# Three groups of tiles instead of two, with the output projection moved into the branch merge and a rewritten expert selection

## The chip, the core and the metric

The kernel is one program on one core of a Trainium2 chip. The metric is the device time of one execution in microseconds (us), less being better. The engines named below are TensorE (PE, its weight loads PEld), VectorE (DVE), ScalarE (ACT), GpSimd (POOL) and SyncE (SP). SP issues nearly all plain transfers, POOL the indirect ones (gathers).

## The reference, cut to what matters

One step of a one-layer decoder on 1024 prompt tokens and 8 samples, all in float32, width 1024:

```python
n = rmsnorm(x, norm1_w)
qa, ka, va, qb, fb, ib, gb, ga, gbr = split(n @ w_in)       # one projection, 5632 columns
oa = diff_post(diff_attn(qa, ka, va))                       # 4 heads; a sample also reads 512 cached keys
ob = hgrn_post(hgrn(qb, fb, ib), gb)                        # 4 heads, a recurrent 128x128 state each
h = x + (sigmoid(ga) * (oa @ w_branch_a) + sigmoid(gbr) * (ob @ w_branch_b)) @ w_out
n2 = rmsnorm(h, norm2_w)
q = (n2 @ w_query).reshape(t, 8, 2, 64)                     # 8 heads, two halves
s = einsum('thcd,hcnd->thcn', q, sub_keys)                  # 128 keys a half
s1, i1 = top_k(s[:, :, 0], 16); s2, i2 = top_k(s[:, :, 1], 16)
cs, ci = top_k(s1[..., :, None] + s2[..., None, :], 16)     # the best 16 of 256 pairs
e1, e2 = i1[ci // 16], i2[ci % 16]; idx = e1 * 128 + e2     # 16384 experts
w = softmax(cs)
y = rmsnorm(h + sum(w * gelu(n2 . expert_u[idx]) * expert_v[idx]), norm_f_w)
```

## The kernel before, in words

The 1032 tokens are 9 tiles: tiles 0 to 7 hold 128 prompt tokens each, tile 8 the 8 samples. The program is a row of stages; between two stages every engine meets at a barrier, so a stage lasts as long as its slowest engine, and a queue of transfers that an engine owns is drained too.

`GROUPS` cuts the tiles into group a (tiles 0 to 3) and group b (tiles 4 to 8). After `normalise` each group goes through `project` (16 blocks of 128 columns with the weights held and the tokens moving, then three blocks of 512 columns by tile), `attend_prompt`, in the last group `attend_sample`, `hgrn`, `hgrn_out`, `merge` (the two gated branches, 8 blocks of 128 columns, `mt` written to memory) and `fronts`. `fronts` takes one tile after the other: output projection, sum, second norm, query product, scores, selection of 16 experts in each of 8 heads. Every group loads all weights again.

The experts are evaluated in two ways. Tiles 0 to 4 (`GATHERED`) gather: a tile has 128 slots (8 heads by 16), and for one slot POOL gathers 128 rows of 8 KB (u and v of an expert for each token, 1.05 MB), DVE takes the dot product with u and later adds v with its weight, and ACT makes the coefficient between them. The class `Side` does this beside the stages of group b and after: `SHARES` says how many slots a stage takes and of how many tiles; in a stage the slots are handed out in equal steps on ACT and DVE (`side.act(k, total)`, `side.dve(k, total)`), and an engine passes such a step only when its slots are done. The ring holds 8 slots, and POOL runs 6 ahead:

```python
to = min(self.open * SLOTS, self.due(done, total) + RING - self.LAG)
```

Tiles 5 to 7 (`DENSE`) are done in the stage `dense`, against all experts: 128 blocks, each with 512 KB of u and 512 KB of v, and every eighth block 1.5 MB of weights that the stage `spread` has written to `wd`. All slots that are still open (640 in all) are shared out evenly over these 128 blocks. In a block SP issues, in this order on one queue:

```python
sp.dma_start(us[j % 3], io["ut"][j])
if j % WB == 0: sp.dma_start(ws[k % 2], io["wd"][...])
sp.dma_start(vs[j % 3], io["vd"][j])
```

The trace shows a float32 matmul as two records.

Of the kernel before, what the change touches and what calls it, by code (L numbers as in the profile page):

```python
# [16 lines left out]
P = 128  # L17
# [7 lines left out]
H = 4  # L25
# [22 lines left out]
GROUPS = ((0, 4), (4, NT))  # L48
# [7 lines left out]
ENTRIES = 2  # L56

# [280 lines left out]
def project(nc, top, io, c, g, side):  # L338
# [3 lines left out]
    with ExitStack() as st:  # L342
# [4 lines left out]
        wn = [m.sb(f"wn{u}", [P, KD, 512]) for u in range(1 if g.lo else 2)]  # L347
# [949 lines left out]
def merge(nc, top, io, c, g, side):  # L1297


    NSL = len(g.slices)  # L1300
    with ExitStack() as st:
        m, banks = Region(c["arena"], c["free"]), Banks(nc, st)

        w_out = None if g.lo else m.sb("w_out", [P, KD, D])


        low = Region(c["arena"]) if g.lo else m
        empty = Region(c["arena"], 2 * H * T + g.hi * H * DV) if g.lo and not g.sampled else m
# [15 lines left out]
        m_saved = [top.sem(f"m_saved{u}") for u in range(2)]  # L1324
        w_out_landed = top.sem("m_w_out_landed")
        chain = top.sem("m_chain")
        block = st.enter_context(nc.Block())

        @block.sync
        def _(sp):  # L1330
# [4 lines left out]
            for k in range(KD):  # L1335
# [3 lines left out]
                sp.dma_start(wg[u][0][:], io["w_t"][CGA + k]).then_inc(w_landed[u], 16)  # L1339
                sp.dma_start(wg[u][1][:], io["w_t"][CGB + k]).then_inc(w_landed[u], 16)  # L1340
                sp.dma_start(wb[u][0][:], io["wa"][k]).then_inc(w_landed[u], 16)
                sp.dma_start(wb[u][1][:], io["wb"][k]).then_inc(w_landed[u], 16)
                if k >= 1:
                    sp.wait_ge(sums_done, NSL * k)
                    sp.dma_start(io["mt"][k - 1][:, tok], mt[(k - 1) % 2][:]).then_inc(m_saved[(k - 1) % 2], 16)
# [61 lines left out]
class Nothing:  # L1407
# [7 lines left out]
    def stage(self, build):  # L1415
        pass
# [950 lines left out]
```

## Time and profile before

| | |
|---|---|
| median of 3 runs | 4350.61 us (4340.58 to 4355.84) |
| the profiled execution, its own time | 4364.11 us |
| its span in the trace | 4362.4 us |
| busy: PE / DVE / ACT / POOL | 3033.5 / 2654.2 / 976.6 / 1012.8 us |
| moved by the queues | 1047.10 MB, mean 240 GB/s |
| of it by gathers (software queue) | 704.82 MB |
| slots worked before `dense` / from there on | 250 / 390 of 640 |

The page is to be read by stage: the shares over the whole span mix stages with different limits. Stage limits are seen at the barriers, where all engines stop.

### The profile page before, as it was taken

To read this page: it belongs to the slowest core of one execution; us is meant where nothing else is said; L and a number is where in the kernel's file an instruction comes from. 1 tells how busy PE (TensorE), PEld (TensorE's weight loads), DVE (VectorE), ACT (ScalarE), POOL (GpSimd) and SP (SyncE) were. 2 spreads that over 40 slices of the span, in tenths; PEclk is the share of its full clock that TensorE was granted. 3 is DMA by queue.
4 is the path that set the end of the run, shared out by engine and by line. 5 is a ranking of instruction groups with operands and counts; after the bars stand their busy time and mean duration, and the time that the engine had idled before them with its cause. 6 is when DMAs were issued, how large, how long until landed. Compare 5 with 4: busy or idle time off the path is not lost. (4 is left out here: it accounts for less than half of the span.)

```text
span 4362.4 us, 29544 instructions
## 1 busy us (share of the span) xinstructions
PE 3033.5 (70%) x9270; PEld 1625.7 (37%) x9270; DVE 2654.2 (61%) x4913; ACT 976.6 (22%) x2346; POOL 1012.8 (23%) x746
## 2 busy tenths in 40 slices
PE   6974596629755443478465155798888888989987
PEld 3432243317323211167231154344444444444443
DVE  1044213975469758658399897466656666666657
ACT  1035200101126216324011143111111111111111
POOL 0000000003333452134000022233333333333332
PEclk9977798869877567589787587799999999999998
DMA  5201322129767566489431255789999999999996
GB/s 180 89 29 33 138 89 96 34 97 351 283 233 254 201 221 231 168 314 410 168 111 67 69 218 218 297 342 369 370 369 361 347 372 356 362 376 374 380 355 268
DMA packets 241516, 1047.10 MB, mean 240 GB/s; under 512 B 24944, under 2 KB 80240, under 8 KB 153792
## 3 DMA queue, kind: packets, MB, share of 16 engines
q0 software_dynamic: 99872, 704.82, 42.4%
q1 hardware_dynamic: 141488, 340.39, 20.7%
q8 instruction: 74, 1.21, 0.1%
q14 instruction: 82, 0.67, 0.0%
HBM read 975.61 MB, written 69.52 MB: 240 GB/s over the span
## 5 line engine op out<-in xcount | busy, mean ns | idle before, releaser
L1492 POOL DMA_INDIRECT arena<-in_experts,arena x640 | 918.7, 1435 | 2308.8 <-DVE arena L1535 2278.4
L1535 DVE SCALAR_TENSOR_TENSOR arena<-arena 128x1024 f32<-128x1024 f32 x640 | 820.6, 1282 | 125.7 <-ACT arena L1513 125.5
L2155 PE MATMUL d_s_ps<-arena 128*128 128x384 f32 x2048 | 743.1, 517 | 193.7 <-DMA arena<-in_ut 193.1
L1571 DVE CUSTOM_DVE_ANT_0 arena<-arena 128x1024 f32<-128x1024 f32 x640 | 781.5, 1221 | 34.4 <-DMA arena<-in_experts,arena 33.7
L2164 PE MATMUL d_acc<-arena 128*128 128x512 f32 x1536 | 679.5, 592 | 0.0
L2155 PEld LDWEIGHTS d_s_ps<-arena 128*128 128x128 f32 x2048 | 403.2, 201 | 553.2 <-DMA arena<-in_ut 254.7
L2208 DVE TENSOR_TENSOR arena<-arena 128x384 f32<-128x384 f32 x128 | 71.7, 561 | 585.8 <-ACT arena L2186 395.0
L2164 PEld LDWEIGHTS d_acc<-arena 128*128 128x128 f32 x1536 | 291.4, 190 | 341.2 <-issue 307.0
L1511 ACT ACTIVATE arena<-arena 128x1 f32<-128x1 f32 x640 | 129.5, 202 | 1200.6 <-DVE arena L1571 1200.0
L1467 POOL DMA_DIRECT2D arena<-records_scratch x5 | 3.0, 606 | 950.4 <-POOLq L159 950.4
L1513 ACT ACTIVATE arena<-arena 128x1 f32<-128x1 f32 x640 | 188.4, 294 | 21.0
L1685 PE MATMUL b_f_a_ps<-arena 128*128 128x512 f32 (+1 forms) x320 | 152.9, 639 | 52.1 <-DMA new<-in_norm 44.3
L1938 PE MATMUL w_w_ps<-arena 128*128 128x128 f32 x768 | 117.5, 325 | 93.7 <-DVE arena L1977 93.7
L471 PE MATMUL ptb<-arena 128*128 128x260 f32 x512 | 117.6, 390 | 87.4 <-DMA arena<-in_w_t 87.3
L2186 ACT ACTIVATE arena<-d_s_ps 128x384 f32<-128x384 f32 x128 | 62.9, 492 | 465.2 <-PE d_s_ps L2155 465.2
L639 DVE TENSOR_TENSOR a_sc<-a_sc,cmask 128x128 f32<-128x128 f32 x32 | 7.9, 294 | 240.8 <-PE a_sc L543 240.8
L1938 PEld LDWEIGHTS w_w_ps<-arena 128*128 128x128 f32 x768 | 112.9, 238 | 98.5 <-DVE arena L1977 98.5
L1367 PE MATMUL b_mg_ps<-arena 128*128 128x260 f32 x512 | 123.6, 397 | 36.1 <-DMA arena<-in_wb 36.1
L1685 PE MATMUL a_f_a_ps<-arena 128*128 128x512 f32 x256 | 123.8, 644 | 21.8 <-DMA new<-in_norm 13.9
L471 PEld LDWEIGHTS ptb<-arena 128*128 128x128 f32 x512 | 98.5, 194 | 106.3 <-issue 87.0
L1367 PE MATMUL a_mg_ps<-arena 128*128 128x512 f32 x256 | 114.2, 599 | 24.2 <-DMA arena<-in_wb 24.2
L483 PE MATMUL pnb<-arena 128*128 128x512 f32 (+1 forms) x240 | 109.0, 615 | 25.2 <-DMA arena<-in_w_n 25.2
(374 smaller groups left out, 3450.5 us busy)
## 6 DMA issues: line engine op xcount, KB each, us to landing
arena<-in_ut SPq DMA_DIRECT2D x128, 512.0 KB
arena<-in_vd SPq DMA_DIRECT2D x128, 512.0 KB, 8.0
arena<-in_w_t SPq DMA_DIRECT2D x64, 512.0 KB, 4.2
wd_scratch<-arena SPq DMA_DIRECT2D x12, 2048.0 KB, 8.2
arena<-wd_scratch SPq DMA_DIRECT2D x16, 1536.0 KB, 26.0
arena<-in_w_n SPq DMA_DIRECT2D x6, 2048.0 KB, 13.4
arena<-in_experts,arena POOLq DMA_INDIRECT x648, 9.5
arena<-in_w_out SPq DMA_DIRECT2D x2, 4096.0 KB, 13.0
```

Source lines behind the costliest of these rows:

```text
L471: last = nc.tensor.matmul(pt[u][s][:, 0:n], wt[u][:, d, :], xnt[:, d, a:a + n], start=(d == 0), stop=(d == KD - 1))
L483: last = nc.tensor.matmul(out[0:rows(t), :], xnt[:, d, a:a + rows(t)], wn[u][:, d, :], start=(d == 0), stop=(d == KD - 1))
L1367: nc.tensor.matmul(g_ps[q % 2][x][:, 0:n], wg[u][x][:, d, :], xnt[:, d, t0:t0 + n], start=(d == 0), stop=(d == KD - 1))
L1492: pool.indirect_dma_start(out=c["ring"][:, s0 % RING, :], out_offset=None, in_=self.io["experts"], in_offset=bass.IndirectOffsetOnAxis(ap= ...
L1511: act.activation(c["dots"][:, r], c["dots"][:, r], ACT.Gelu).then_inc(self.gel_ready, 1)
L1513: act.activation(c["coef"][:, r], c["dots"][:, r], ACT.Copy, scale=self.entry(i)["w"][:, s0:s0 + 1]).then_inc(self.coef_ready, 1)
L1535: dve.scalar_tensor_tensor(out=h, in0=c["ring"][:, r, D:2 * D], scalar=c["coef"][:, r:r + 1], in1=h, op0=ALU.mult, op1=ALU.add).then_inc(s ...
L1571: dve.tensor_tensor_reduce(out=u, in0=u, in1=self.entry(i)["n2"], scale=1.0, scalar=0.0, op0=ALU.mult, op1=ALU.add, accum_out=c["dots"][:, ...
L1685: last = nc.tensor.matmul(a_ps[0:R, n * 512:(n + 1) * 512], lhs[:, k, 0:R], rhs[:, k, n * 512:(n + 1) * 512], start=(k == 0), stop=(k == K ...
L1938: last = nc.tensor.matmul(w_ps[f % 4][:, k % 4, :], e1[n % 2][:, k, :], e2[n % 2][:, k, :], start=True, stop=True)
L2155: last = nc.tensor.matmul(s_ps[j % 2][:, 0:DN], us[j % 3][:, k, :], n2t[:, :, k, :], start=(k == 0), stop=(k == KD - 1))
L2164: last = nc.tensor.matmul(acc[x][:, n * 512:(n + 1) * 512], a[j % 3][:, x * P:(x + 1) * P], vs[j % 3][:, n * 512:(n + 1) * 512], start=(j ...
```

## The change

- `GROUPS` becomes tiles 0 to 2 (a), 3 and 4 (b), 5 to 8 (c). The gathered tiles are then all routed by the end of group b. The slots start beside group b, at the end of group a; `SHARES` is by group and stage: 146 slots beside group b, 198 beside group c, 26 in `spread` and `sample_experts`, the rest in `dense`.
- `merge` keeps `mt` on the chip and goes on, after its 8 blocks, with the output projection of all tiles of the group, the sum with x and the second norm. Of its 11 side steps 8 lie behind the blocks, two more slots' worth of steps ahead of the sum, one at the end.
- `fronts` becomes `route`: queries by head with the weights held and the tokens moving, scores and the two top-16 lists head by head for all tiles, then tile by tile the pairs.
- Pairs: of the 16 by 16 sums only 64 are formed (`corners`), those that can be among the best 16.
- The keys of a chosen pair are found by halving: ACT copies the 16 candidates to every slot, and four predicated copies on DVE halve them.
- `project` has two buffers for its 512-column weights in every group.

```diff
-GROUPS = ((0, 4), (4, NT))
+GROUPS = ((0, 3), (3, 5), (5, NT))
+CAND = 64
...
-        wn = [m.sb(f"wn{u}", [P, KD, 512]) for u in range(1 if g.lo else 2)]
+        wn = [m.sb(f"wn{u}", [P, KD, 512]) for u in range(2)]
...
+        steps = NSL * KD + 3
...
+            for j in range(KD):
+                if j in (0, 2):
+                    sp.wait_ge(slice_done, NSL * (KD - 1 + j // 2))
+                if j >= 4:
+                    sp.wait_ge(out_done, j - 3)
+                sp.dma_start(w_out[j % 4], io["w_out"][:, j, :]).then_inc(w_out_landed[j % 4], 16)
...
+            pe.wait_ge(sums_done, NSL * KD)
+            for j in range(KD):
+                pe.wait_ge(w_out_landed[j % 4], 16 * (j // 4 + 1))
+                for n, t, R, cols in tiles:
+                    for x in range(2):
+                        last = nc.tensor.matmul(acc[n][0:R, x, :], mt[:, j, cols],
+                                                w_out[j % 4][:, x * 512:(x + 1) * 512],
+                                                start=(j == 0), stop=(j == KD - 1))
+                    if j == KD - 1:
+                        last.then_inc(h_done, 1)
+                if j < KD - 1:
+                    last.then_inc(out_done, 1)
+            for n, t, R, cols in tiles:
+                pe.wait_ge(n2_ready, n + 1)
+                for k in range(KD):
+                    last = nc.tensor.transpose(t_ps[n][:, k, 0:R], hn[n][0:R, 1, k * P:(k + 1) * P], ident[0:R, 0:R])
+                last.then_inc(n2_turned, 1)
...
-                    side.dve(q + 1, NSL * KD)
+                    side.dve(q + 1, steps)
+            side.dve(steps - 1, steps)
...
+            add(*tiles[0])
+            for n, t, R, cols in tiles:
+                if n + 1 < NG:
+                    add(*tiles[n + 1])
+                dve.wait_ge(sq_done, n + 1)
+                v.tensor_scalar(sm[0:R, n, 1:2], sm[0:R, n, 0:1], 1.0 / D, EPS, ALU.mult, ALU.add).then_inc(ms_ready, 1)
+                dve.wait_ge(rms_ready, n + 1)
+                link(v.reciprocal(sm[0:R, n, 1:2], sm[0:R, n, 1:2]))
+                v.scalar_tensor_tensor(out=hn[n][0:R, 1, :], in0=hn[n][0:R, 0, :], scalar=sm[0:R, n, 1:2],
+                                       in1=norm2[0:R, :], op0=ALU.mult, op1=ALU.mult).then_inc(n2_ready, 1)
+            side.dve(steps, steps)
...
-def fronts(nc, top, io, c, g, side, low):
+def route(nc, top, io, c, g, side):
+    corners = [(0, 0, 1, 16), (16, 1, 3, 8), (40, 4, 4, 4), (56, 8, 8, 1)]
+        steps = HP + 4 * NG
...
+            def query(h):
+                pe.wait_ge(w_q_landed[h % 2], 16 * (h // 2 + 1))
                 for k in range(KD):
+                    last = nc.tensor.matmul(q_ps[h % 2][:, 0:g.n], w_q[h % 2][:, k, :], n2t[:, k, :],
+                                            start=(k == 0), stop=(k == KD - 1))
+                last.then_inc(q_done, 1)
...
+            query(0)
+            query(1)
+            pe.wait_ge(keys_landed, 16)
+            for h in range(HP):
+                scores(h)
+                if h + 2 < HP:
+                    query(h + 2)
...
+                for x in range(2):
+                    nc.scalar.copy(picks[x][0:R].rearrange("p (h s) k -> p h s k", h=HP),
+                                   bcast(i16f[0:R, :, x, :], [R, HP, TOPK, TOPK], 2)).then_inc(picks_ready, 1)
...
+            for h in range(HP):
+                dve.wait_ge(s_done, h + 1)
...
+                side.dve(h + 1, steps)
...
+                for k in range(4):
+                    link.wait()
+                    for x, bits in enumerate((bit1, bit2)):
+                        left = TOPK >> k + 1
+                        pairs = picks[x][0:R].rearrange("p s (a b) -> p s a b", a=left)
+                        link.mark(v.copy_predicated(pairs[:, :, :, 0], bcast(bits[k][0:R], [R, SLOTS, left], 2),
+                                                    pairs[:, :, :, 1 << k]))
...
-SHARES = {project: (64, 4, False), attend_prompt: (40, 4, False), attend_sample: (16, 4, False), hgrn: (30, 4, False),
-          hgrn_out: (4, 4, False), merge: (60, 4, False), fronts: (16, 4, False), spread: (16, 5, False),
-          sample_experts: (4, 5, False), dense: (640, 5, True)}
+SHARES = {("b_", project): (46, 3, False), ("b_", attend_prompt): (16, 3, False), ("b_", hgrn): (18, 3, False),
+          ("b_", hgrn_out): (4, 3, False), ("b_", merge): (52, 3, False), ("b_", route): (10, 3, False),
+          ("c_", project): (56, 5, False), ("c_", attend_prompt): (24, 5, False),
+          ("c_", attend_sample): (18, 5, False), ("c_", hgrn): (24, 5, False), ("c_", hgrn_out): (10, 5, False),
+          ("c_", merge): (54, 5, False), ("c_", route): (12, 5, False), ("c_", spread): (20, 5, False),
+          ("c_", sample_experts): (6, 5, False), ("c_", dense): (640, 5, True)}
```

What the change moves is seen at three places. The first is POOL in the stage `dense`: each row is a run of gathers (`in_experts`), a store of a finished tile (`y`) or the load of a tile's records. Before:

```order
L1492 DMA arena<-in_experts,arena 128x2048 x40
L1474 DMA y<-arena 128x1024
L1492 DMA arena<-in_experts,arena 128x2048 x24
L1467 DMA arena<-records_scratch 128x2304
L1492 DMA arena<-in_experts,arena 128x2048 x104
L1474 DMA y<-arena 128x1024
L1492 DMA arena<-in_experts,arena 128x2048 x24
L1467 DMA arena<-records_scratch 128x2304
L1492 DMA arena<-in_experts,arena 128x2048 x104
L1474 DMA y<-arena 128x1024
L1492 DMA arena<-in_experts,arena 128x2048 x88
L1474 DMA y<-arena 128x1024
```

In the changed kernel, the same stage:

```order
L1579 DMA arena<-in_experts,arena 128x2048 x48
L1561 DMA y<-arena 128x1024
L1579 DMA arena<-in_experts,arena 128x2048 x24
L1554 DMA arena<-records_scratch 128x2304
L1579 DMA arena<-in_experts,arena 128x2048 x104
L1561 DMA y<-arena 128x1024
L1579 DMA arena<-in_experts,arena 128x2048 x88
L1561 DMA y<-arena 128x1024
```

Before, 384 gathers stood in `dense`; now 264 do, and 120 have moved into earlier stages.

The second place is PE in group a, from the last merge block on. Before (`a_mg_ps` gates, `a_mb_ps` branches, `a_f_a_ps` the two products of 1024 columns, `a_f_t_ps` transposes, `a_f_s_ps` scores):

```order
L1370 MATMUL a_mb_ps<-arena 128x512 x4
L1301 UNCONDITIONAL_BRANCH
L1680 UNCONDITIONAL_BRANCH
L1685 MATMUL a_f_a_ps<-arena 128x512 x16
L1695 MATMUL a_f_t_ps<-ident,arena 128x128 x8
L1685 MATMUL a_f_a_ps<-arena 128x512 x16
L1702 MATMUL a_f_t_ps<-ident,arena 128x128 x8
L1711 MATMUL a_f_s_ps<-arena 128x128 x16
L1685 MATMUL a_f_a_ps<-arena 128x512 x16
```

In the changed kernel (`a_m_ps` holds the merge and the output projection, `a_r_q_ps` queries, `a_r_s_ps` scores):

```order
L1408 MATMUL a_m_ps<-arena 128x384 x4
L1416 MATMUL a_m_ps<-arena 128x512 x48
L1426 MATMUL a_m_ps<-ident,arena 128x128 x24
L1308 UNCONDITIONAL_BRANCH
L1743 UNCONDITIONAL_BRANCH
L1748 MATMUL a_r_q_ps<-arena 128x384 x16
L1759 MATMUL a_r_s_ps<-arena 128x128 x6
L1748 MATMUL a_r_q_ps<-arena 128x384 x8
```

The output projection of a tile stood between the scores of two tiles, beside the selection on DVE; now that of all tiles stands in one piece, ahead of every score.

The third place is DVE at the end of one tile's selection. Before (the rows after the pairs' top 16):

```order
L1810 TENSOR_TENSOR arena<-arena 128x128
L1818 TENSOR_SCALAR arena<-arena 128x128
L1821 CAST arena<-arena 128x128
L1822 TENSOR_TENSOR arena<-arena,iota 128x2048
L1824 TENSOR_TENSOR arena<-arena 128x2048
L1825 TENSOR_REDUCE arena<-arena 128x128
```

In the changed kernel (the same place):

```order
L1859 TENSOR_TENSOR arena<-arena 128x128
L1862 TENSOR_SCALAR arena<-arena 128x128
L1863 TENSOR_SCALAR arena<-arena 128x128
L1865 TENSOR_SCALAR arena<-arena 128x128 x4
L1867 TENSOR_SCALAR arena<-arena 128x128
L1868 SCALAR_TENSOR_TENSOR arena<-arena 128x128
L1870 SCALAR_TENSOR_TENSOR arena<-arena 128x128
L1873 SCALAR_TENSOR_TENSOR arena<-arena 128x128 x4
L1877 TENSOR_SCALAR arena<-arena 128x128 x4
L1886 COPY_PREDICATED arena<-arena 128x1024 x2
L1886 COPY_PREDICATED arena<-arena 128x512 x2
L1886 COPY_PREDICATED arena<-arena 128x256 x2
```

The six passes over 128x2048 (three for each half) have become eighteen short ones and predicated copies of 1024, 512, 256 and 128 columns, two of each.

## Rows read from the trace of the kernel before

**Rows 1.** Windows by stage: length, busy (count) of five engines, PEclk, DMA share, GB/s.

```profile
41.80:256.30 214.50, 197.72 (x464) 87.47 (x464) 0.00 (x0) 18.66 (x32) 0.00 (x0) 0.95 0.31 108
256.30:344.00 87.70, 52.89 (x200) 31.59 (x200) 50.25 (x152) 37.09 (x95) 0.00 (x0) 0.62 0.04 13
344.00:486.70 142.70, 59.86 (x256) 32.59 (x256) 63.56 (x136) 69.93 (x136) 0.00 (x0) 0.69 0.13 39
486.70:677.90 191.20, 166.94 (x384) 73.15 (x384) 15.85 (x24) 9.98 (x17) 0.00 (x0) 0.94 0.33 121
677.90:958.10 280.20, 144.26 (x448) 69.39 (x448) 222.49 (x856) 26.52 (x34) 0.00 (x0) 0.76 0.15 55
958.10:1276.40 318.30, 231.00 (x776) 143.02 (x777) 150.52 (x190) 49.61 (x183) 111.47 (x72) 0.86 0.82 311
1276.40:1464.20 187.80, 102.49 (x456) 67.58 (x456) 168.70 (x272) 110.80 (x202) 55.23 (x40) 0.72 0.64 229
1464.20:1627.40 163.20, 72.32 (x119) 20.18 (x119) 94.74 (x112) 19.05 (x48) 89.22 (x80) 0.63 0.61 206
1627.40:1861.00 233.60, 84.95 (x340) 41.37 (x340) 165.37 (x288) 110.20 (x230) 41.08 (x34) 0.64 0.57 196
1861.00:2092.80 231.80, 175.09 (x768) 149.93 (x768) 159.58 (x228) 81.56 (x184) 89.77 (x62) 0.88 0.91 361
2092.80:2479.20 386.40, 176.95 (x560) 78.00 (x560) 314.36 (x1118) 52.66 (x85) 15.00 (x16) 0.73 0.27 97
2479.20:2763.70 284.50, 162.95 (x843) 127.49 (x843) 223.25 (x167) 104.76 (x149) 53.27 (x28) 0.78 0.51 195
2763.70:4362.40 1598.70, 1395.31 (x3584) 694.62 (x3584) 1006.20 (x1332) 271.67 (x929) 551.75 (x390) 0.94 0.92 358
```

**Rows 2.** Costliest groups, on the page: PE's scores in the last stage, with its idle time.

```profile
L2155 PE MATMUL d_s_ps<-arena 128*128 128x384 f32 x2048 | 743.1, 517 | 193.7 <-DMA arena<-in_ut 193.1
```

**Rows 3.** Timeline of PE in the last stage (start, length, engine, line).

```profile
2829.86 8.23 PE L2155 MATMUL d_s_ps<-arena 128*128 128x384 f32 x16 [7.37 <-DMA arena<-in_ut]
...
2843.08 5.34 PE L2155 MATMUL d_s_ps<-arena 128*128 128x384 f32 x16
2848.25 5.31 PE L2164 MATMUL d_acc<-arena 128*128 128x512 f32 x12
2853.40 5.34 PE L2155 MATMUL d_s_ps<-arena 128*128 128x384 f32 x16
```

**Rows 4.** Timeline of PE, group a: after a head of hgrn, after a tile's norm.

```profile
389.97 1.11 PE L1107 MATMUL a_hg_tp<-ident,arena 128*128 128x128 f32 x4 [13.94 <-DVE arena L1069]
...
706.72 1.97 PE L1695 MATMUL a_f_t_ps<-ident,arena 128*128 128x128 f32 x8 [5.60 <-DVE arena L1768]
```

**Rows 5.** Timeline of DVE in fronts, group a: the last tile's selection.

```profile
900.94 3.26 DVE L1777 MAX8 arena<-a_f_s_ps 128x8 f32<-128x128 f32 x16
...
920.77 2.29 DVE L1800 TENSOR_TENSOR arena<-arena 128x2048 f32<-128x2048 f32 x1
923.09 2.71 DVE L1777 MAX8 arena<-arena 128x8 f32<-128x256 f32 x8
...
938.47 0.29 DVE L1810 TENSOR_TENSOR arena<-arena 128x128 f32<-128x128 f32 x1
954.70 0.29 DVE L1838 TENSOR_TENSOR arena<-arena 128x128 f32<-128x128 f32 x1
```

**Rows 6.** Timeline of DVE at the end of merge in group b: two slots.

```profile
2074.38 1.28 DVE L1535 SCALAR_TENSOR_TENSOR arena<-arena 128x1024 f32<-128x1024 f32 x1
...
2076.72 1.28 DVE L1535 SCALAR_TENSOR_TENSOR arena<-arena 128x1024 f32<-128x1024 f32 x1
```

**Rows 7.** Timeline of POOL: its last gather in merge of group b.

```profile
2080.62 0.94 POOL L1492 DMA_INDIRECT arena<-in_experts,arena  x1 [0.67 <-DVE arena L1535]
```

**Rows 8.** Busy time (windows) at the start of project, group b.

```profile
963.00:1001.00 38.00, 24.29 (x102) 20.28 (x103) 11.13 (x16) 5.06 (x17) 12.04 (x11) 0.79 1.02 417
```

**Rows 9.** Timeline of PE in project, group b: a block of 512 columns.

```profile
1148.76 36.72 PE L483 MATMUL pnb<-arena 128*128 128x512 f32 x80 [12.47 <-DMA arena<-in_w_n]
```

More of the change, by code:

```diff
@@ L1346, in _ @@
[L1346 to L1353 removed]
+                sp.dma_start(wg[u][0], io["w_t"][CGA + k]).then_inc(w_landed[u], 16)
@@ L1413 @@
     act = pool = dve
-    def stage(self, build):
-        pass
 class Side:
@@ new lines, in route @@
+        rest = m.sb("rest", [P, NG, 4, SLOTS])
+        zz = m.sb("zz", [P, HP])
+        picks = [low.sb(f"picks{x}", [P, SLOTS, TOPK]) for x in range(2)]
+        q_ps = [banks.ps(g.name + f"r_q_ps{u}", [P, 512]) for u in range(2)]
+        s_ps = [banks.ps(g.name + f"r_s_ps{u}", [P, 2, 4, NK]) for u in range(2)]
+        sem = lambda n: top.sem("r_" + n)
+        keys_landed, norm_f_landed = sem("keys_landed"), sem("norm_f_landed")
+        w_q_landed = [sem(f"w_q_landed{u}") for u in range(2)]
@@ L1834, in weights @@
-            def weights(n, R):
+                link(v.tensor_scalar(line[0:R], step8[0:R], 1.0, 0.0, ALU.subtract, ALU.max))
+                link(v.scalar_tensor_tensor(out=line[0:R], in0=step4[0:R], scalar=6.0, in1=line[0:R],
+                                            op0=ALU.subtract, op1=ALU.max))
+                link.mark(v.scalar_tensor_tensor(out=first[0:R], in0=place, scalar=48.0, in1=line[0:R],
+                                                 op0=ALU.subtract, op1=ALU.max))
+                for k, end in enumerate((56.0, 56.0, 40.0, 16.0)):
+                    link.mark(v.scalar_tensor_tensor(out=bit2[k][0:R], in0=place, scalar=end, in1=part2[k][0:R],
+                                                     op0=ALU.is_lt, op1=ALU.mult))
@@ new lines, in _ @@
+                link.wait()
+                one, two = picks[0][0:R, :, 0], picks[1][0:R, :, 0]
+                link.mark(v.scalar_tensor_tensor(out=line[0:R], in0=one, scalar=float(NK), in1=two,
+                                                 op0=ALU.mult, op1=ALU.add))
+                link.mark(v.tensor_copy(rest[0:R, n, 2, :], one))
+                link(v.tensor_copy(rest[0:R, n, 3, :], two))
+                v.tensor_copy(rest[0:R, n, 0, :].bitcast(U32), line[0:R]).then_inc(idx_ready, 1)
@@ L2276, in program @@
         c["free"] = kept.at
-        a, b = (Group("abc"[n] + "_", lo, hi) for n, (lo, hi) in enumerate(GROUPS))
-        for build in (project, attend_prompt, hgrn, hgrn_out, merge):
-            stage(nc, build, io, c, a, Nothing())
-        stage(nc, fronts, io, c, a, Nothing(), None)
+        groups = [Group("abc"[n] + "_", lo, hi) for n, (lo, hi) in enumerate(GROUPS)]
+        for build in (project, attend_prompt, hgrn, hgrn_out, merge, route):
+            stage(nc, build, io, c, groups[0], Nothing())
         ring = Region(c["arena"], kept.at)
```

440 lines of the change are left out of this document (192 added, 248 removed).

## The prediction

> **What bounds the kernel now.** I read the windows by stage first [rows 1]: in each line the length, busy time with counts for PE, PEld, DVE, ACT and POOL, PE's clock, the DMA share and GB/s. In order they are, for group a, project, attend, hgrn with hgrn_out, merge, fronts; for group b project, attend_prompt, attend_sample, hgrn with hgrn_out, merge, fronts; then spread with sample_experts, and dense. Two kinds of stage are to be seen. In group a the DMA share is 0.04 to 0.33 and no gather runs (POOL x0). Project and merge of group b have shares of 0.82 and 0.91 with 311 and 361 GB/s, dense 0.92 with 358: there the gathers of 1.05 MB and the weights fill the queues. The attends, hgrn and fronts are chains between engines, with a mean granted clock of 0.62 to 0.76.
>
> For dense I then went to the page's groups: the scores' matmuls wait 193.7 us, 193.1 for `in_ut` [rows 2]. The timeline of PE there [rows 3] gives two prices: 16 records of 384 columns take 5.17 us (2843.08 to 2848.25), 0.323 each, and 12 of 512 columns 5.15, 0.43 each. So a block that has its weights lasts 10.32 us, and 128 of them 1321; the stage takes 1598.7. The first row there shows a wait of 7.37 us for `in_ut`.
>
> **Group a with three tiles.** A record costs by its columns, 0.107 us less from 512 to 384 [rows 3]. Project: 16 blocks x 8 x 2 records x 0.107 = 27, and one tile fewer in three 512-column blocks, 48 records x 0.43 = 21: 214.5 becomes 166. Here two buffers existed already. Attend: three quarters of 87.7, 66. Hgrn: four heads begin with 13.94 us in which PE waits for DVE [rows 4]; the rest of 142.7, 87, is 5.4 for each of 16 pairs of head and tile; four fewer, and 3 off the preparation, give 118. Merge: 384 records x 0.107 = 41 off 191.2, leaves 150. Added are the output projection, 3 tiles x 32 records x 0.43 = 41, the second norm (5.60 us from a product to its transposes [rows 4], three times, partly overlapped: 15) and 4 for its first weights: 210.
>
> **Selection.** It sets the time of fronts once PE has no more to do. In the last tile of group a [rows 5] the 16 lists take 900.94 to 920.77, 19.8; the tail to 955.0 takes 34.2. In the changed kernel the lists are made head by head, with eight waits: 20.9. In the tail, the top 16 of 256 took 923.09 to 938.47, 15.4, in 40 instructions. An instruction of 256 costs 2.71/8 = 0.34, of 128 3.26/16 = 0.20, so by the line 0.13 of 64; I take 0.17, 7 in all, since a short instruction of 128 elements takes up to 0.29 too. The key lookup took 16.5; now there are 18 short operations (0.29 each, 5.2) and predicated copies of 3840 columns together. No row shows one: 2048 columns of a tensor_tensor cost 2.29 [rows 5], which gives 4.3; half is 2.1, double 8.6. With 2 for the 64 sums, a cast and the end, the tail is 18.5, a tile 39.4. ACT's copies of the candidates (2 x 2048 columns, at most 4.6 by the same row) lie beside the short operations and cost nothing; without that cover up to 4.6 a tile. Route begins with PE alone: two heads' queries, 32 records x 0.323 = 10, and 9 of first loads (28 us from the stage's start to the first transposes of 706.72, less 5.60 and 32 x 0.43 [rows 1, 4]). Group a: 20 + 3 x 39.4 + 2 = 140. The output projection, which lay beside the last tile's selection, lies bare in merge now; that is in the 41 above.
>
> Group a: 166 + 66 + 118 + 210 + 140 = 700, against 916.3: **-216**.
>
> **Groups b and c, where one group stood.** All weights of a group are loaded once more: 14.7 MB in project, 16.8 in merge, 4.2 in route. And 344 slots lie beside these stages, before 230 (250 less the 20 in spread and sample_experts). A slot costs DVE 2.34 us from one to the next (2074.38 to 2076.72 [rows 6]) and the queues 1.05 MB. A stage in which gathers are in flight ends after their drain: POOL's last gather of merge is issued at 2080.62 [rows 7], the stage ends at 2092.80: 12.
>
> The rate decides. The highest that I found is 417 GB/s, over 38 us at a share of 1.02 [rows 8]; over whole stages 358 and 361 [rows 1]. Divided by their shares these are 389 and 397. I take 385 for the time in which transfers run, and count starts, norms and drains on top; 358 and 417 are the bounds.
> - project: with gathers, weights, tokens and results 72 MB in b and 87 in c (before, 311 GB/s x 318.3 us = 99). 72/0.385 = 187 + 11 = 198; 87/0.385 = 226 + 22 = 248. The second buffer takes away two waits of 12.5 us for `in_w_n` that group b had [rows 9]; without it both would be that much longer.
> - attend_prompt: 187.8 less 40 x 2.34 leaves 94 for four tiles. Two tiles and 16 slots: 47 + 37 + 6 = 90; three tiles and 24 slots: 71 + 56 + 9 = 136. attend_sample, two slots more: 163.2 + 5 = 168.
> - hgrn and hgrn_out: two tiles, 142.7 - 8 x 5.4 - 2 = 97, and 22 slots, 51 us of DVE: 97 if all are hidden, 97 + 57 at the rate of before ((233.6 - 142.7)/35 = 2.6 a slot). I take 38, in between: 135. Group c with 34 slots as before, four pairs fewer: 233.6 - 22 - 4 = 208.
> - merge: 74 MB in b, 84 in c: 192 and 218, and the start (18), the drain (12), and norms after the product that nothing covers (6, 11): 228 and 259.
> - route: 20 + 2 x 39.4 + 10 x 2.34 + 8 of drain = 130; four tiles (8 rows cost DVE as much as 128), 20 + 158 + 28 + 8 = 214.
>
> b: 198 + 90 + 135 + 228 + 130 = 781. c: 248 + 136 + 168 + 208 + 259 + 214 = 1233. Together 2014 against 1521.1: **+493**. spread and sample_experts, six slots: **+14**.
>
> **Dense.** 264 gathers in place of 384, 277 MB, with 134 of u and v and 25 of `wd`: 436 MB, 3.41 a block, 9.5 us at 358 GB/s, under 10.32. PE becomes the bound. The floor is 1321 and 26 of start and end, 1347. Above it were 252 us of waits. Each of the 16 `wd` loads (1.57 MB, 4.4 us, less the 0.8 to spare) still holds up u and v behind it in SP's queue: 16 x 3.6 = 58. So 1405, **-194**; bounds 1347, and 1465 if each still costs 7.37.
>
> **Sum.** -216 + 493 + 14 - 194 = +97. The profiled execution took 4364.1, so 4461; it lay 13.5 above the median: **4447**.
>
> **Rivals.**
> - The queues carry more, and it is faster. Project and merge of b and c move 317 MB in 933 us, 340 GB/s on average. At the 417 of [rows 8] throughout they take 760: -173, 4274. From 385 on average, starts and drains included, the kernel is faster by 0.3%. For it: the share was only 0.82 in project before [rows 1], with two weight waits that go. Against it: 361 over merge, where drain and start are included as they are now.
> - The queues carry less: 317 MB at the 358 GB/s of dense [rows 1] take 885, not 823, in the transfer part: +62, 4509. Against it stands [rows 8]. The Trainium skill, "DMA: Bandwidth & Descriptors", section "Where 436 GB/s comes from", names about 358 GB/s as what one core gets from HBM, and 435 as the ceiling of the fabric. By its first figure this rival would hold, by its second the one before. The trace agrees with the first over long stages and exceeds it in the short window of [rows 8].
> - Dense reaches its floor, 1347: 4389.
> - The `wd` loads stall dense as before, 1465: 4507.
> - None of the slots in b's hgrn is hidden (+19), and predicated copies are twice as dear (9 x 4.3 = 39): 4505. If the shortened lists of 64 cost as much as those of 128, 9 tiles add 11 us, which changes no sign.
>
> **Chances.** Forecast 0.42, with its own range 4395 to 4500 (rates from 365 to 405); faster queues 0.28; slower queues 0.10; dense at its floor 0.08; `wd` 0.08; exposed slots 0.04. A measurement of this kernel tells about 0.3% from no change, 13 us. Faster: the first rival without its slow tail, 0.26, and 0.02 from the forecast's; the same: 0.06; slower: 0.66. For 8 in 10 I leave out below 4285 some 0.15 (the first rival's fast half) and above 4535 some 0.05.
>
> **What would show it.** Right: group a ends near 742; project and merge of b and c last 198, 228, 248, 259 with shares near 0.9; the tail of a tile's selection takes about 18.5; dense lasts 1405 with PE's scores waiting under 80 us in all. Wrong: GB/s near 400 over those four stages; PE's scores in dense waiting for DVE or ACT in place of `in_ut`; route longer than 140 in group a because the queries or ACT's copies of the candidates are waited for. The argument falls if the slots of a stage are no longer what ends it, for then 493 is too much.

## The result and the profile after

The changed kernel takes 4486.48 us (median of 4 runs, 4478.12 to 4489.98) against 4352.82 (4 runs): 1.031 times, 95% interval 1.0284 to 1.0335. The forecast was 4447. The profiled execution took 4478.12, its span is 4476.4.

The windows by stage of the changed kernel (length; busy time and counts of PE, PEld, DVE, ACT, POOL; PE's clock, DMA share, GB/s), to be held against [rows 1]. In order: a project, attend, hgrn with hgrn_out, merge, route; the same five of b; c project, attend_prompt, attend_sample, hgrn with hgrn_out, merge, route; spread with sample_experts; dense.

```profile
41.70:206.00 164.30, 148.45 (x412) 77.63 (x412) 0.00 (x0) 14.62 (x28) 0.00 (x0) 0.96 0.36 128
206.00:271.40 65.40, 37.96 (x132) 22.62 (x132) 35.35 (x114) 25.63 (x71) 0.00 (x0) 0.53 0.04 13
271.40:389.60 118.20, 46.62 (x192) 25.07 (x192) 49.69 (x116) 59.60 (x115) 0.00 (x0) 0.67 0.11 36
389.60:589.70 200.10, 174.87 (x504) 96.78 (x504) 20.85 (x36) 16.44 (x30) 0.00 (x0) 0.92 0.35 126
589.70:753.20 163.50, 52.13 (x224) 31.19 (x224) 139.53 (x698) 17.45 (x18) 0.00 (x0) 0.66 0.11 37
753.20:945.60 192.40, 116.99 (x360) 78.48 (x361) 108.03 (x136) 30.72 (x118) 73.61 (x54) 0.80 0.97 394
945.60:1028.10 82.50, 43.45 (x164) 27.94 (x164) 68.75 (x124) 47.39 (x92) 20.91 (x16) 0.62 0.60 210
1028.10:1159.70 131.60, 34.69 (x128) 17.80 (x128) 87.06 (x162) 74.35 (x150) 25.57 (x22) 0.58 0.59 200
1159.70:1366.50 206.80, 130.46 (x464) 95.90 (x464) 137.65 (x188) 58.75 (x146) 74.18 (x52) 0.80 0.93 373
1366.50:1509.90 143.40, 39.39 (x192) 31.51 (x192) 119.67 (x503) 23.34 (x41) 11.19 (x10) 0.63 0.32 110
1509.90:1747.40 237.50, 181.32 (x468) 83.99 (x468) 133.47 (x168) 39.99 (x145) 93.88 (x58) 0.89 0.90 344
1747.40:1879.80 132.40, 78.74 (x360) 52.71 (x361) 115.06 (x186) 81.36 (x139) 31.36 (x24) 0.77 0.56 197
1879.80:2046.40 166.60, 73.61 (x119) 20.32 (x119) 99.43 (x118) 20.05 (x52) 92.63 (x82) 0.61 0.64 214
2046.40:2258.50 212.10, 71.62 (x276) 34.76 (x276) 152.43 (x268) 100.72 (x209) 43.36 (x34) 0.61 0.60 210
2258.50:2507.90 249.40, 193.01 (x544) 98.62 (x544) 150.80 (x202) 65.27 (x158) 86.51 (x56) 0.88 0.87 342
2507.90:2748.10 240.20, 60.48 (x256) 34.25 (x256) 211.46 (x964) 35.92 (x52) 11.77 (x12) 0.61 0.22 76
2748.10:3043.90 295.80, 173.95 (x843) 138.56 (x843) 237.37 (x185) 108.87 (x160) 65.33 (x34) 0.74 0.56 208
3043.90:4476.40 1432.50, 1355.04 (x3584) 677.31 (x3584) 722.60 (x967) 209.62 (x686) 353.64 (x268) 0.98 0.81 310
```

| part | before | after | difference | forecast |
|---|---|---|---|---|
| group a | 916.3 | 711.5 | -204.8 | -216 |
| groups b and c | 1521.1 | 1994.9 | +473.8 | +493 |
| spread, sample_experts | 284.5 | 295.8 | +11.3 | +14 |
| dense | 1598.7 | 1432.5 | -166.2 | -194 |
| sum | | | +114.1 | +97 |

The route lines show DVE busy for 139.5 of 163.5 us in group a, and PE for 52: the selection sets these stages. In dense PE is busy for 1355 of 1432 at a clock of 0.98, and the queues' rate fell from 358 to 310 GB/s. The page's group of the scores there, which answers to [rows 2], shows the wait for u at 69 us, from 194:

```profile
L2184 PE MATMUL d_s_ps<-arena 128*128 128x384 f32 x2048 | 706.4, 497 | 69.1 <-DMA arena<-in_ut 68.4
```

The timeline of DVE at the last tile's selection of group a (start, length, line), against [rows 5]:

```profile
723.26 0.29 DVE L1845 CAST arena<-arena 128x256 f32<-128x256 uint32 x1
723.47 0.90 DVE L1848 TENSOR_TENSOR arena<-arena 128x128 f32<-128x128 f32 x4
724.40 1.11 DVE L1806 MAX8 arena<-arena 128x8 f32<-128x64 f32 x8
...
731.77 0.29 DVE L1859 TENSOR_TENSOR arena<-arena 128x128 f32<-128x128 f32 x1
...
735.38 13.09 DVE L1886 COPY_PREDICATED arena<-arena 128x1024 f32<-128x1024 uint32 x8
748.50 0.37 DVE L1890 SCALAR_TENSOR_TENSOR arena<-arena 128x128 f32<-128x128 f32 x1
...
749.96 0.29 DVE L1899 TENSOR_TENSOR arena<-arena 128x128 f32<-128x128 f32 x1
```

The tail lasts 27.0 us (723.26 to 750.25), where I had 18.5 and the kernel before 34.2. The top 16 of 64 take 7.4 (7 forecast), the short operations of the lookup 3.4 (5.2 forecast; they are 17, the eighteenth that I counted is the subtraction of line 1859, which stood there before too), but the eight predicated copies take 13.1 in place of 4.3. From the end of the top 16 on, the new lookup takes 18.5 us, 2 more than the old one's 16.5. All that the selection gains comes from the 64 pairs.

### The profile page after: what moved, and what is told of

Read it like the earlier page. It is cut to its first block and busy times, and to the rows that moved or that the text cites. A ratio compares the mean times of both kernels' runs of the same rounds, so it can differ in the third digit from the quotient of the medians.

```text
span 4476.4 us, 30247 instructions
## 1 busy us (share of the span) xinstructions
PE 3023.7 (68%) x9294; PEld 1654.8 (37%) x9294; DVE 2608.5 (58%) x5173; ACT 1044.3 (23%) x2433; POOL 989.9 (22%) x746
## 3 DMA queue, kind: packets, MB, share of 16 engines
q8 instruction: 75, 1.23, 0.1%
## 5 line engine op out<-in xcount | busy, mean ns | idle before, releaser
L1579 POOL DMA_INDIRECT arena<-in_experts,arena x640 | 894.0, 1397 | 2642.1 <-DVE arena L1622 2614.5
L2184 PE MATMUL d_s_ps<-arena 128*128 128x384 f32 x2048 | 706.4, 497 | 69.1 <-DMA arena<-in_ut 68.4
L2184 PEld LDWEIGHTS d_s_ps<-arena 128*128 128x128 f32 x2048 | 386.4, 192 | 405.3 <-DMA arena<-in_ut 119.7
L473 PE MATMUL ptb<-arena 128*128 128x256 f32 x256 | 74.4, 459 | 153.9 <-DMA arena<-in_w_t 153.9
L473 PE MATMUL ptc<-arena 128*128 128x392 f32 x256 | 94.6, 527 | 114.7 <-DMA arena<-in_w_t 114.7
L1979 ACT COPY arena<-w_w_ps 128x512 f32<-128x512 f32 x96 | 96.7, 1060 | 128.8 <-PE w_w_ps L1967 128.5
L473 PEld LDWEIGHTS ptb<-arena 128*128 128x128 f32 x256 | 59.5, 236 | 168.7 <-issue 157.5
L1886 DVE COPY_PREDICATED arena<-arena 128x1024 f32<-128x1024 uint32 (+7 forms) x72 | 116.5, 1783 | 1.7
L1405 PE MATMUL c_m_ps<-arena 128*128 128x392 f32 x256 | 89.6, 504 | 31.3 <-DMA arena<-in_wb 31.3
L473 PEld LDWEIGHTS ptc<-arena 128*128 128x128 f32 x256 | 51.0, 203 | 158.0 <-issue 127.0
```

The costliest lines, as they stand in the source:

```text
L473: last = nc.tensor.matmul(pt[u][s][:, 0:n], wt[u][:, d, :], xnt[:, d, a:a + n], start=(d == 0), stop=(d == KD - 1))
L1405: nc.tensor.matmul(g_ps[q % 2][x][:, 0:n], wg[u][x][:, d, :], xnt[:, d, t0:t0 + n], start=(d == 0), stop=(d == KD - 1))
L1579: pool.indirect_dma_start(out=c["ring"][:, s0 % RING, :], out_offset=None, in_=self.io["experts"], in_offset=bass.IndirectOffsetOnAxis(ap= ...
L1886: link.mark(v.copy_predicated(pairs[:, :, :, 0], bcast(bits[k][0:R], [R, SLOTS, left], 2), pairs[:, :, :, 1 << k]))
L1979: nc.scalar.copy(out[q % 2][:, :, k:k + 4].rearrange("p e t -> p t e"), w_ps[f % 4][:]).then_inc(four_taken, 1)
L2184: last = nc.tensor.matmul(s_ps[j % 2][:, 0:DN], us[j % 3][:, k, :], n2t[:, :, k, :], start=(k == 0), stop=(k == KD - 1))
```

## Experiments

Theory 1: the third group costs by itself. Theory 2: it is free, and the slots laid beside b and c cost more than they give back in dense.

**No slots, in either kernel.**

```diff
-        side = Side(nc, c, io)
+        side = Nothing()
...
```

> The kernel before with no slot worked at all: no gather, no dot product, no sum over gathered experts, so that y of tiles 0 to 4 is not written. It gives the time of the stages alone. Group a stays at 916. For group b I expect project 225, attend_prompt 95, attend_sample 150, hgrn with hgrn_out 180, merge 197, fronts 350, together 1197 where 1521 stood; spread and sample_experts 275; dense at its floor, 1350. Sum about 3780. This run is the base for its twin, the changed kernel without slots. Theory 1 (three groups cost by themselves: weights loaded and chains begun once more) expects the twin 113 us longer, of it -205 in group a and +318 in groups b and c. Theory 2 (three groups are free, and the cost lies in the slots that were moved beside them) expects the twin within 30 us or shorter.

> The changed kernel with no slot worked at all, so that y of tiles 0 to 4 is not written. Theory 1: group a 711 as measured; b: project 117, attend 47, hgrn with hgrn_out 97, merge 143, route 116, together 520; c: project 188, attend 71, attend_sample 150, hgrn with hgrn_out 155, merge 225, route 206, together 995; spread and sample_experts 275, dense 1350. Sum about 3890, 113 above its twin. Theory 2: within 30 us of the twin or below it.

3847.82 and 3935.37 us, one run each: the changed kernel is 87.6 longer. Both lie above what I expected (3780 and 3890), and their difference below the 113 of theory 1. Windows of the kernel before without slots (group b; spread with sample_experts; dense):

```profile
962.90:2254.70 1291.80, 830.04 (x3019) 495.63 (x3019) 514.23 (x1515) 208.59 (x383) 61.80 (x64) 0.79 0.21 71
2254.70:2499.30 244.60, 152.70 (x843) 117.35 (x843) 176.45 (x107) 98.11 (x109) 7.50 (x8) 0.81 0.34 141
2499.30:3846.00 1346.70, 1324.63 (x3584) 677.11 (x3584) 80.06 (x140) 69.62 (x139) 0.00 (x0) 0.99 0.36 122
```

The changed kernel without slots (b; c; spread with sample_experts; dense):

```profile
752.70:1291.20 538.50, 331.92 (x1308) 232.34 (x1308) 176.45 (x672) 107.83 (x206) 0.00 (x0) 0.78 0.27 94
1291.20:2341.80 1050.60, 643.97 (x2023) 319.61 (x2023) 394.86 (x1307) 175.24 (x297) 61.74 (x64) 0.77 0.23 76
2341.80:2586.90 245.10, 157.92 (x843) 122.22 (x843) 176.65 (x107) 99.01 (x109) 7.49 (x8) 0.78 0.34 140
2586.90:3933.60 1346.70, 1324.54 (x3584) 677.27 (x3584) 80.00 (x140) 69.61 (x139) 0.00 (x0) 0.99 0.36 122
```

Dense is 1346.7 in both, the floor of 1347 in my sum. Groups b and c take 1589.1 against 1291.8, +297.3, and group a -210.2. So theory 2 falls as the main cause: 88 us are there without any slot, and the slots add 21 by the profiles (542 - 521 below), 46 by the medians. Their cost, with slots less without: before 229 us for 230 slots in group b, 40 for 20 in spread and sample_experts, 252 for 390 in dense, 521 in all; after 406 for 344, 51 for 26, 86 for 270, 542. What dense gives back (166) is nearly what the other stages take (177 and 11).

The twins differ in more than the third group, though: the moved projection, the new selection and the second weight buffer are in the changed one too. Their windows, added up by kind of stage, show where the 88 arise:

| stages, all groups, no slots | before | after | difference |
|---|---|---|---|
| project | 475.9 | 472.5 | -3.4 |
| attend_prompt, attend_sample | 396.9 | 406.3 | +9.4 |
| hgrn, hgrn_out | 328.9 | 375.5 | +46.6 |
| merge with fronts or route | 1011.2 | 1045.7 | +34.5 |

The sums of the hgrn windows without slots, before and after:

```profile
sum 328.90, PE 147.77 PEld 76.95 DVE 148.66 ACT 145.38 POOL 0.00; mean PE 73.88 PEld 38.47 DVE 74.33 ACT 72.69 POOL 0.00
sum 375.50, PE 156.94 PEld 82.08 DVE 156.18 ACT 173.87 POOL 0.00; mean PE 52.31 PEld 27.36 DVE 52.06 ACT 57.96 POOL 0.00
```

The code of the attends and of hgrn is the same in both kernels. The 47 us of hgrn are therefore the third group's; by the sums no engine is busy for half of that time. The 9 us of the attends are not far from what one stage differs by from run to run (attend of group a in the kernel before, where no slot is worked: 87.7 in its own profile, 90.0 in the one without slots). In project, where the weights are loaded once more, no loss shows without slots, with the second buffer's gain included. Merge with route mixes the third group, the moved projection and the new selection; no run separates these.

**The predicated copies left out.**

```diff
-                        link.mark(v.copy_predicated(pairs[:, :, :, 0], bcast(bits[k][0:R], [R, SLOTS, left], 2),
-                                                    pairs[:, :, :, 1 << k]))
```

> The changed kernel without the predicated copies (a pair's keys are then always the first candidates, so other experts are gathered than the reference's). If the copies lie on the path of every tile's selection, 9 x 13.1 = 118 us go, about 4368 in all, and group a's route falls from 163.5 to 124. If something else stands behind them (ACT's copies of the candidates, a store), less than half of that goes.

4370.09 us, 1.0028 times before (1.0015 to 1.0042), 116 less than with the copies, where 118 were expected; route takes 125.2, 119.2 and 188.2 us, 114.5 less in the three groups. The copies lie on the path of every tile.

**Neighbouring elements.** The bits are taken from the highest, so `picks[:, :, 0:left]` is overwritten from the block behind it.

```diff
-                for k in range(4):
+                for k in (3, 2, 1, 0):
...
-                        link.mark(v.copy_predicated(pairs[:, :, :, 0], bcast(bits[k][0:R], [R, SLOTS, left], 2),
-                                                    pairs[:, :, :, 1 << k]))
+                        link.mark(v.copy_predicated(picks[x][0:R, :, 0:left],
+                                                    bcast(bits[k][0:R], [R, SLOTS, left], 2),
+                                                    picks[x][0:R, :, left:2 * left]))
```

> The changed kernel with the halving begun at the highest bit, so that each predicated copy reads and writes neighbouring elements (8, 4, 2, 1 of a slot) in place of every second, fourth, eighth, sixteenth one; result and element counts are the same. If the price of 13.1 us for 3840 columns is by elements, the time stays within 0.3% and the eight copies take 13.1. If it comes from the strides, they fall towards the 4.3 us that an addition of as many columns would take, and 9 x 8.8 = 79 us go.

4443.58 us, 1.0191 (1.016 to 1.0222): 43 less, between the two theories. The groups of this line by form (busy time, mean ns), of the changed kernel:

```profile
L1886 DVE COPY_PREDICATED arena<-arena 128x512 f32<-128x512 uint32 x16 | 37.6, 2541 | 0.3
L1886 DVE COPY_PREDICATED arena<-arena 128x1024 f32<-128x1024 uint32 x16 | 37.5, 2445 | 0.7
L1886 DVE COPY_PREDICATED arena<-arena 128x256 f32<-128x256 uint32 x16 | 18.4, 1327 | 0.3
L1886 DVE COPY_PREDICATED arena<-arena 128x128 f32<-128x128 uint32 x16 | 10.2, 822 | 0.3
```

and of this run:

```profile
L1885 DVE COPY_PREDICATED arena<-arena 128x1024 f32<-128x1024 uint32 x16 | 25.0, 1626 | 0.7
L1885 DVE COPY_PREDICATED arena<-arena 128x512 f32<-128x512 uint32 x16 | 15.4, 1044 | 0.3
L1885 DVE COPY_PREDICATED arena<-arena 128x256 f32<-128x256 uint32 x16 | 10.3, 742 | 0.3
L1885 DVE COPY_PREDICATED arena<-arena 128x128 f32<-128x128 uint32 x16 | 10.2, 823 | 0.3
```

512 columns taken one in four cost as much as 1024 taken one in two (2541 and 2445 ns); in runs of four and eight they cost 1044 and 1626. The last copy writes one element in sixteen in both kernels, and costs the same, 0.82. The means of 1044 and 1626 mix two levels, however. The copies of 1024 columns in groups a and b, then those in group c:

```profile
L1885 DVE COPY_PREDICATED arena<-arena 128x1024 f32<-128x1024 uint32 x10 | 17.9, 1866 | 0.4
L1885 DVE COPY_PREDICATED arena<-arena 128x1024 f32<-128x1024 uint32 x6 | 7.1, 1226 | 0.3
```

Those of 512 columns take 1244 and 712 there; in the changed kernel itself, with strides, the groups do not differ (2445 in each). Shape and runs are the same in all groups. In group c `picks` lies in another region of the arena, and the buffers beside it have other sizes, so the place in memory may do it; no run tries that. The eight copies of a tile now take 8.6 us in group a and 6.3 in group c, from 13.0.

The kernel before has a predicated copy too, of 128 columns side by side in hgrn:

```profile
L1083 DVE COPY_PREDICATED arena<-bmask,a_hg_a 128x128 f32<-128x128 uint32 x16 | 4.9, 304 | 12.9 <-PE a_hg_a L1116 12.9
```

0.30 us there against 0.82, but its mask is not repeated and its data comes from `a_hg_a`, in the memory that matmuls write to, so more differs than the layout. With the count held, the layout makes a factor of 1.3 to 2.0 at 1024 columns, 2.0 to 3.6 at 512 and 1.8 at 256 (1327 and 742 ns). By strides, one element costs 2.4 ns at a stride of two, 5.0 at four and 5.2 at eight. Repeated reads of the mask, which these copies also have, were not tried by themselves.

**Forty slots moved into dense.**

```diff
-("b_", project): (46, ... ("b_", merge): (52, ... ("c_", project): (56, ... ("c_", merge): (54, ...
+("b_", project): (38, ... ("b_", merge): (42, ... ("c_", project): (46, ... ("c_", merge): (42, ...
```

> The changed kernel with 40 slots moved from project and merge of groups b and c into dense (304 there in place of 264). Theory 1, with dense bound by PE and room in its queues (310 GB/s where 358 were carried before): dense stays within 15 us, and each slot taken out of the other stages gives back 1.4 to 2.7 us, 56 to 108 in all: about 4410. The rival: dense pays for each slot what the two kernels differ by, (1598.7 - 1432.5) / 120 = 1.4 us; then dense grows by 56 and the time stays between 4430 and 4490.

4469.95 us, 1.0264 (1.0222 to 1.0306); the interval overlaps that of the changed kernel, so a gain of some 16 is not certain. In the profile dense is 1474.8, 42 more, the four stages 38 less together (project of c does not move: 238.5). Theory 1's free room in dense is wrong: 330 GB/s are carried now, under the 358 of before, and yet PE's wait for u grows from 69.1 to 99.4.

**The `wd` loads in three pieces, in both kernels.**

```diff
-                if j % WB == 0:
...
-                    sp.dma_start(ws[k % 2].rearrange("p q e t -> p q (e t)"),
-                                 io["wd"][:, :, j * 32:(j + WB) * 32].rearrange("q p n -> p q n")
+                if j == 0:
+                    for x in range(ND):
+                        piece(0, x)
+                if j % WB >= WB - ND and j // WB + 1 < BLOCKS // WB:
+                    piece(j // WB + 1, j % WB - WB + ND)
...
```

`piece(k, x)` issues a third of load k. The pieces go out in the last three of the eight blocks before the load is needed, so they are smaller and also earlier.

> The changed kernel with each of the 16 wd loads of 1.5 MB cut into three of 0.5 MB, issued in the last three blocks of the eight before it is needed. If these loads hold up u and v behind them in SP's queue (my term of 58 us), the 69 us of PE's wait for u fall to about 20 and the time by 45, to 4440. If the waits come from the gathers' bursts, nothing changes.

> The kernel before with the same cut of the wd loads. Its dense moves 572 MB at 358 GB/s. If that is all that the queues carry, dense stays at 1599 and the time within 0.3%. If the eighth blocks' stalls leave the queues idle, up to 50 us go: the rate rises towards 370 GB/s, 4300.

The changed kernel falls to 4456.33, 1.0246 (1.0203 to 1.0289); the kernel before to 4294.65, 0.9881 (0.9834 to 0.9928). Scores and window of dense, the changed kernel with pieces:

```profile
L2190 PE MATMUL d_s_ps<-arena 128*128 128x384 f32 x2048 | 694.9, 491 | 43.6 <-DMA arena<-in_ut 42.7
```

```profile
3052.70:4447.70 1395.00, 1343.20 (x3584) 671.67 (x3584) 722.57 (x967) 209.59 (x686) 353.67 (x268) 0.99 0.83 319
```

and the kernel before with pieces:

```profile
L2161 PE MATMUL d_s_ps<-arena 128*128 128x384 f32 x2048 | 722.8, 506 | 146.2 <-DMA arena<-in_ut 145.5
```

```profile
2760.60:4292.10 1531.50, 1375.70 (x3584) 683.16 (x3584) 1006.19 (x1332) 271.67 (x929) 551.70 (x390) 0.97 0.94 373
```

In the changed kernel dense is 37 shorter, in the kernel before 67. There the same bytes go at 373 GB/s: the 358 of [rows 1] were not what the queues can carry, they held the stalls behind `wd`. In the changed kernel PE's wait for u falls to 44 us, not to the 20 expected.

PE's timeline shows the stall directly. Leaving out the first block, the changed kernel waits 52 us for u, 33 of it at the block right behind a `wd` load; with pieces 27 and 3. In the kernel before it is 106 of 177, with pieces 5 of 129. Such a wait costs twice, for the records behind it last longer. One block right behind a `wd` load in the changed kernel, and the next (timeline; then windows of the two, with PE's clock):

```profile
3322.91 7.13 PE L2184 MATMUL d_s_ps<-arena 128*128 128x384 f32 x16 [2.56 <-DMA arena<-in_ut]
3335.03 5.34 PE L2184 MATMUL d_s_ps<-arena 128*128 128x384 f32 x16
3322.90:3330.00 7.10, 7.08 (x17) 3.98 (x18) 2.76 (x4) 0.50 (x2) 2.62 (x2) 0.76 0.84 284
3335.00:3340.20 5.20, 5.20 (x17) 3.01 (x16) 0.85 (x1) 0.22 (x1) 1.39 (x2) 1.00 0.75 267
```

Over all of dense PE is busy for 1325 us without slots, 1355 in the changed kernel and 1395 in the kernel before, at clocks of 0.99, 0.98 and 0.94. So of the 86 us that slots cost in dense of the changed kernel, 53 are waits (69.1 less the 16.2 that stand there without slots too) and 30 are slower records.

**64 pairs alone, in the kernel before.** Its lookup with iota stays; the two ranks of a pair come from short operations, cut here.

```diff
-                c4 = comb[0:R].rearrange("p h (a b) -> p h a b", a=TOPK)
-                link.mark(v.tensor_tensor(c4, bcast(s16[0:R, :, 0, :], shape, 3), bcast(s16[0:R, :, 1, :], shape, 2),
-                                          ALU.add))
+                for at, a, na, nb in CORNERS:
+                    shape = [R, HP, na, nb]
+                    link.mark(v.tensor_tensor(
+                        comb[0:R, :, at:at + na * nb].rearrange("p h (a b) -> p h a b", a=na),
+                        bcast(s16[0:R, :, 0, a:a + na], shape, 3), bcast(s16[0:R, :, 1, 0:nb], shape, 2), ALU.add))
...
```

> The kernel before with one part of the change alone: only 64 of the 256 pairs are formed, the two ranks of a pair are worked out by short operations, and the keys are looked up as before by a comparison with iota. Per tile the sums fall by 1.2 us, the top 16 by 7.9, and the short operations add 2: 7 us, over nine tiles 64. If DVE sets the end of fronts for every tile, the time falls by about 60, to 4290; if only the last tile of each group has its selection bare, by 14.

4299.31 us, 0.9866 (0.9823 to 0.9909). fronts falls from 280.2 to 252.3 and from 386.4 to 347.1: 7.0 and 7.9 us for each tile, so DVE sets every tile.

**Both repairs in the changed kernel.** The diffs of neighbouring elements and of pieces together.

> The changed kernel with both repairs at once, the halving on neighbouring elements and the wd loads in three pieces. They act in different stages (route, dense), so their gains should add: 43 + 30 = 73 us, about 4413, and it should still be slower than the kernel before by over 1%. That would say that neither of the two, but the third group, makes the change slower. If it comes to within 0.3% of the kernel before, the third group costs next to nothing.

4413.92 us, 1.0132 (1.01 to 1.0163), as the sum of the two gains says, and still slower.

**One buffer for the 512-column weights.**

```diff
-        wn = [m.sb(f"wn{u}", [P, KD, 512]) for u in range(2)]
+        wn = [m.sb(f"wn{u}", [P, KD, 512]) for u in range(1 if g.lo else 2)]
```

> The changed kernel with one buffer in place of two for the 512-column weights in project of groups b and c, as it was before. My prediction says that both projects are then two waits of 12.5 us longer, 25 each, 50 in all: about 4536. If the gathers fill the queues anyway, the weights only land at another time, and the time stays within 0.3%.

4542.62 us, 1.0431 (1.041 to 1.0453). Project takes 220.1 in b and 267.0 in c, 28 and 30 more. Timeline of PE in project of b, this run, with two waits of the kind of [rows 9]:

```profile
907.28 16.70 PE L485 MATMUL pnb<-arena 128*128 128x512 f32 x32 [16.14 <-DMA arena<-in_w_n]
936.42 14.07 PE L485 MATMUL pnb<-arena 128*128 128x512 f32 x28 [12.45 <-DMA arena<-in_w_n]
```

and in the changed kernel, where one short wait stands:

```profile
909.93 14.00 PE L485 MATMUL pnb<-arena 128*128 128x512 f32 x32 [1.60 <-DMA arena<-in_w_n]
```

**A faster version.** The kernel before with 64 pairs and pieces, then with the slots dealt out by what they cost:

> The kernel before with 64 pairs and with the wd loads in three pieces. Alone they gave 55 and 60 us; in different stages they should add: about 4240. If one hides the other, 4290.

```diff
-attend_sample: (16, ...   merge: (60, ...   fronts: (16, ...   spread: (16, ...   sample_experts: (4,
+attend_sample: (36, ...   merge: (64, ...   fronts: (0, ...    spread: (0, ...    sample_experts: (0,
```

> The same, and the slots dealt out by what they cost. Stage by stage, the profile of before less that of the run without slots gives us per slot: fronts 41/16 = 2.6, spread and sample_experts 40/20 = 2.0, attend_sample 5/16 = 0.3, merge 38/60 = 0.6, dense 252/390 = 0.65. The 36 slots of the first two go: 20 more in attend_sample, 4 more in merge, 12 more in dense. If a slot's cost is that of its stage, 81 go and 15 + 8 + 12 come back: about 4195. If the cost is a slot's own wherever it stands, the time stays within 0.3% of its twin.

4246.02 us, 0.9732 (0.971 to 0.9755), and 4216.01, 0.9676 (0.9655 to 0.9697): 138 us below the kernel before. The second gains 30, not 45 (by the prices that I list, 20, 4 and 12 slots would have come to 16 us, not the 35 of my sum, and the gain to 65): in its profile fronts gives back 39, spread and sample_experts 42, but attend_sample takes 28 (193.1 for 164.7), 1.4 for each of its 20 further slots, not 0.3, and dense 18, 1.5 for each of 12, not 0.65. The price of a slot in a stage is thus not constant: the first 16 of attend_sample cost 0.3 each. No run shows what ends the room there.

The first of the two runs is also the counterpart of the changed kernel with both repairs: both form 64 pairs and load `wd` in pieces. What still differs (third group, moved projection, lookup, second buffer, places of the slots) makes 4413.92 against 4246.02, 168 us.

## Why the prediction held, and where it was off

- **The third group costs more than it gives.** Right. Where the sum has +97, the profiles show +114, and 88 remain with no slots at all. The twin runs show 47 of these in hgrn, where only the grouping changes, and 9 in the attends; another 35, in merge and route, are not split between the third group, the moved projection and the selection. Repairing copies and `wd` leaves +1.3%.
- **Group a, -216.** Measured -205. Project, attend and hgrn are within 2 us (164.3, 65.4, 118.2); merge was 10 shorter than forecast, route 23 longer (163.5 for 140).
- **Selection.** The term of the sum that was most mis-sized. Lists and top 16 were right, the predicated copies cost 13.1, not 4.3: 9 x 8.8 = 79 us, of which the route stages show 63 (163.5 + 143.4 + 240.2 against 140 + 130 + 214). Even my bound "double" (8.6) was too low. I wrote that no row shows such a copy, and priced them by a tensor_tensor's columns. That was a lapse: hgrn has one (0.30 us for 128 columns). By its columns, 3840 would have cost 9.1 us, twice my price and near the 8.6 measured with runs in group a, but still under 13.1: what no row of before shows is the stride, and I did not name it as what differs.
- **b and c, +493.** Measured +474. That it is so near is luck, for the errors cancel: route +40, the two merges -31 (206.8 and 249.4 for 228 and 259), the two projects -16, the attends -13, hgrn in all nearly 0. The merges' start and norm, which I added to the transfer time, lie partly beside transfers: merge of b moved 77 MB (373 GB/s over 206.8 us), and with my 36 us of start, drain and norms taken off that would be 451 GB/s, above any rate seen here. The split within attend_prompt was wrong: I took 40 slots at 2.34 as bare and so 94 for four tiles, but without slots that stage takes 148.6, and 40 slots cost 39, 1.0 each. Two errors of opposite sign gave 90 and 136 for the measured 82.5 and 132.4.
- **The second `wn` buffer.** Right in kind, 28 and 30 us where I had 25.
- **Dense, -194.** Measured -166. The floor is exact (1346.7 without slots); above it 86 are left, not 58. The waits themselves are 53, near my 58; the 30 us of slower records behind waits are what the sum left out. I laid the 58 on the `wd` loads alone: 33 us of waits stand right behind them, and cutting them gave 37 with the faster records. Why the other waits stay is not settled: PE waits for u at a mean rate well under what the queues have carried, and the wait grows when gathers are added (a_shift40). Gathers in bursts ahead of u would do that; no run separates it.
- **Rivals.** Queues at 358 GB/s fall: project of b carried 394 over 192 us. Faster queues were half right: 394 and 373 in b, but 344 and 342 in c, where PE is busy for 181 of 237 and 193 of 249 us; the four stages take 886 us, not 933 and not the 823 that would have turned the sign. Dense reached neither 1347 nor 1465. Of the last rival, the copies were dearer than twice, but hgrn of b, 131.6, hid part of its slots (94.7 without any). The Trainium skill, "DMA: Bandwidth & Descriptors", section "Where 436 GB/s comes from", gives about 358 GB/s as the limit of one core's memory side, the rate of a memory stack divided by its two cores; the windows of project and merge of b (394 and 373 GB/s), with this program on one core, are above it, so here the measurement decides against the figure.
- **4447 or 4486.** 17 of the 39 us are the sum's; the other 22 are runs: I took 13.5 off for the profiled execution of before, and that of the changed kernel lay 8.4 under its own median.

## What to carry to other kernels

Splitting work into more groups loads every weight again and begins every chain again; a run without the side work prices that apart from the overlap it is meant to allow. Here the chains begun again (hgrn, +47 us) cost most, and the weights loaded again showed no loss in project, with a second buffer and no gathers in the queues. A large change is worth taking apart: here the gain sat in one piece (the 64 pairs), and on the old grouping it made the kernel faster. Where a queue looks full by its mean rate, look for the one large transfer ahead of the small ones first: cutting it and sending it earlier gave 60 us in the kernel before, dealing out the slots anew 30.

## What had not been expected of the hardware

- A predicated copy on DVE of 1024 float32 columns takes 2.45 us at a stride of two, and in runs of eight 1.87 in groups a and b but 1.23 in group c; of 512 columns 2.54 at a stride of four, and in runs of four 1.24 and 0.71. A tensor_tensor of 2048 takes 2.29.
- After a wait of 2.56 us in dense, 16 matmul records took 7.13 us in place of 5.34, at a granted clock of 0.76 in place of 1.00.
- Gathers and weight loads together moved 394 GB/s over a whole stage of 192 us.
